# Modulation sums folded on VectorE and one small product instead of eight transposes

### Which function is being tuned?

```python
mod = (jax.nn.silu(c) @ ada_w[l] + ada_b[l]).reshape(B, N_SUBLAYERS, 3, D_MODEL)
shift, scale, gate = mod[:, :, 0], mod[:, :, 1], mod[:, :, 2]
h = modulate(rms_norm(x, norm_g[l, 0]), shift[:, 0], scale[:, 0])
x = x + 0.5 * gate[:, 0, None, :] * swiglu(h, ffn1_w_in[l], ffn1_w_out[l])
...
def modulate(h, shift, scale):
    return h * (1.0 + scale[:, None, :]) + shift[:, None, :]
```

### Which lines change?

VectorE now transposes the accumulator in 32x32 blocks and sums each row of each block, which leaves 128x32 numbers per group. One product with a constant matrix (ones where row and column agree modulo 32) adds the four quadrants of partitions, and ScalarE copies four pieces of 32x8 into the parameters. TensorE's products are put later in the order of tiles than its transposes were, the groups share one accumulator, and the multiply-adds of the late groups are dealt to the merge's tiles in another way.

```diff
+    c[:, K_FOLD:K_FOLD + P] = i % SUB == j % SUB
...
-        MOD_AT = {("v1", 4): 0, ("v1", 7): 1, ("conv1", 7): 2, ("nsa1", 5): 4, ("last", 0): 5}
-        SUM_AT = [1, 0, 1, 1, 0, 1]
-        X_BANK_FREE = {1: 6}
-        LATE_ADA = [0, 0, 1, 1, 1, 2, 1, 1, 1, 1, 1, 1, 1, 1, 1, 2, 1, 1, 1, 1, 1, 1, 1, 1]
+        MOD_AT = {("v1", 7): 0, ("conv1", 3): 1, ("nsa1", 1): 3, ("nsa1", 5): 4, ("last", 0): 5}
+        SUM_AT = [0, 1, 1, 1, 0, 1, 0, 1, 0]
+        LATE_ADA = [0, 0, 1, 1, 1, 1, 2, 1, 0, 2, 1, 0, 2, 1, 1, 2, 1, 0, 2, 1, 1, 2, 1, 0]
...
             def late_mods(g):
...
-                for j in range(8):
-                    mm = pe.transpose(PS[:, mod_bank(g, j), j % 4 * P:j % 4 * P + P], ADAC2[g % 2][:, j * P:j * P + P], ID)
-                mm.then_inc(sem("mod_sum"), 1)
+                pe.matmul(PS[:, 7, 0:P // SUB * KD], FOLD[:], QSUM[:, SUM_AT[g], :], start=True, stop=True).then_inc(sem("mod_sum"), 1)
...
             def mod_add(g, pl):
...
-                for j in range(8):
-                    m = PAR[:, MOD + 8 * g + j:MOD + 8 * g + j + 1] if pl.iters == 1 else PAR[:, ds(pl.i * 8 + (MOD + 8 * g + j), 1)]
-                    p = PS[:, mod_bank(g, j), j % 4 * P:j % 4 * P + P]
-                    e = act.activation(p, p, ACT.Copy, accum_out=m)
+                for q in range(P // SUB):
+                    r = slice(SUB * q, SUB * q + SUB)
+                    m = PAR[r, MOD + 8 * g:MOD + 8 * g + 8] if pl.iters == 1 else PAR[r, ds(pl.i * 8 + (MOD + 8 * g), 8)]
+                    e = copy(m, PS[r, 7, q:P // SUB * KD:P // SUB])
...
+            def quadrant_sums(turned, g):
+
+                return dve.tensor_reduce(QSUM[:, SUM_AT[g], :], turned[:].rearrange("p (b j) -> p b j", j=SUB), AX, ALU.add)
...
+                    if kt == 7:
+                        chained(ins)
+                        chained(dve.transpose(ADAT2[:], acc[:]))
+                        dve.wait_ge(sem("mod_sum"), g - 1)
+                        ins = quadrant_sums(ADAT2, g)
                     ins.then_inc(sem("ada_used"), 1)
```

More of the change, by code:

```diff
@@ L59 @@
 K_ALL = K_INV + 1
+K_FOLD = K_ALL
 def constants():
-    c = np.zeros((P, K_ALL), np.float32)
+    c = np.zeros((P, K_ALL + P), np.float32)
     r = np.arange(P)
@@ L206, in two_blocks @@
         ADAW = phase("ada_w", 66, [4, D])
-        ADAC = [phase("ada_sum0", 82.5, [D]), phase("ada_sum1", 86.5, [D])]
+        ADAC, ADAT = phase("ada_sum", 82.5, [D]), phase("ada_sum_blocks_T", 86.5, [D])
         ADAW2 = phase("late_ada_w", 48.25, [2, D])
-        ADAC2 = [phase("late_ada_sum0", 64.25, [D]), phase("late_ada_sum1", 68.25, [D])]
+        ADAC2, ADAT2 = phase("late_ada_sum", 64.25, [D]), phase("late_ada_sum_blocks_T", 68.25, [D])
+        QSUM = phase("quadrant_sums", 101.125, [2, P // SUB * KD])
         ROW = nc.alloc_sbuf_tensor_at("rows", [P, 4, T], F32, offset=DENSE)
@@ L247, in two_blocks @@
         OO, XX = phase("delta_o", 80, [DH, P]), phase("delta_x", 84, [DH, P])
-        GROW = phase("decay_sum_rows", 101.25, [P])
+        GROW = phase("decay_sum_rows", 101.125, [P])
+        FOLD = phase("fold_quadrants", 101.625, [P])
         LG = phase("decay_terms", 84, [DH, NT, P])
@@ L544, in half_tok @@
             return slice(256 * half, 256 * half + 256)
-        def mod_bank(g, j):
-            return 7 if j >= 4 else 6
         def first_bank(p, k):
@@ L640, in _ @@
             sp.dma_start(CST[:, K_CM:K_ALL], cst[:, K_CM:K_ALL]).then_inc(sem("biases_loaded"), 16)
+            sp.dma_start(FOLD[:], cst[:, K_FOLD:K_FOLD + P]).then_inc(sem("biases_loaded"), 16)
             def load_compress(k):
@@ L952, in later_rows_turned @@
             def later_rows_turned():
-                pe.wait_ge(sem("biases_loaded"), 16 * 17)
+                pe.wait_ge(sem("biases_loaded"), 16 * 18)
                 for tile, rows, to in ((1, N2, 128), (2, N3, 256), (3, 64, 384)):
@@ L986, in x_back @@
                     pe.wait_ge(x_ready, k - 2)
-                if k == 2:
-                    pe.wait_ge(sem("mod_added"), 1)
                 for n in range(NT):
@@ L1031, in mods @@
                     pl.at_least(pe, sem("mod_added"), g, 1)
-                if g in X_BANK_FREE:
-                    pe.wait_ge(x_ready, X_BANK_FREE[g])
-                for j in range(8):
-                    mm = pe.transpose(PS[:, mod_bank(g, j), j % 4 * P:j % 4 * P + P], ADAC[SUM_AT[g]][:, j * P:j * P + P], ID)
-                mm.then_inc(sem("mod_sum"), 1)
+                pe.matmul(PS[:, 7, 0:P // SUB * KD], FOLD[:], QSUM[:, SUM_AT[g], :], start=True, stop=True).then_inc(sem("mod_sum"), 1)
             def late_mods(g):
@@ L1042, in late_mods @@
                 if g == N_FIRST:
-                    pe.wait_ge(sem("pt_ready"), turned_by(63))
                     pe.wait_ge(sem("y_out"), NT)
-                for j in range(8):
-                    mm = pe.transpose(PS[:, mod_bank(g, j), j % 4 * P:j % 4 * P + P], ADAC2[g % 2][:, j * P:j * P + P], ID)
-                mm.then_inc(sem("mod_sum"), 1)
+                pe.matmul(PS[:, 7, 0:P // SUB * KD], FOLD[:], QSUM[:, SUM_AT[g], :], start=True, stop=True).then_inc(sem("mod_sum"), 1)
             def counted(s, base):
@@ L1974, in body @@
                            .then_inc(sem("conv_base"), 1)
-                        if k == 0:
+                        if k == 4:
                             mod_add(1, pl)
@@ L1999, in _ @@
                 split_hi(act, pl, k + AHEAD)
-                if k == 5:
-                    mod_add(0, pl)
                 if k % 4 == 3:
@@ L2012, in _ @@
             act.dma_start(x_away, XT[:].rearrange("p k t -> p (k t)")).then_inc(sem("x_moved"), 16)
+            mod_add(0, pl)
             conv_stage("conv1", 0)
@@ L2016, in _ @@
             tiles_ready(act, pl, 0)
-            act.wait_ge(sem("biases_loaded"), 16 * 17)
+            act.wait_ge(sem("biases_loaded"), 16 * 18)
             tile_used(act.activation(SMR[:], PS[:, pl.bank(0), :], ACT.Identity, bias=col(SMB)), pl, 0)
-            mod_add(3, pl)
             def log_gates(k):
@@ L2046, in _ @@
                 log_gates(k)
-                if k == 6:
-                    mod_add(4, pl)
+                if k in (2, 6):
+                    mod_add(3 if k == 2 else 4, pl)
             pl = Place("vsw1", 0)
@@ L2517, in late_ada @@
                     g, kt = N_FIRST + b // 8, b % 8
-                    acc = ADAC2[g % 2]
+                    acc = ADAC2
                     if kt:
@@ L2522, in late_ada @@
                     else:
-                        if g - 2 >= N_FIRST:
-                            dve.wait_ge(sem("mod_sum"), g - 1)
                         ins = ts(acc[:], ADAW2[:, b % 2, :], col(SILC), None, ALU.mult)
+                    if kt == 7:
[3 more added lines that the diff above has]
+                        ins = quadrant_sums(ADAT2, g)
                     ins.then_inc(sem("ada_used"), 1)
@@ L2532, in ada @@
                     g, kt = a // 8, a % 8
-                    acc = ADAC[SUM_AT[g]]
+                    acc = ADAC
                     if kt == 0:
-                        before = [q for q in range(g) if SUM_AT[q] == SUM_AT[g]]
-                        if before:
-                            pl.at_least(dve, sem("mod_sum"), before[-1] + 1, 2)
                         ins = ts(acc[:], ADAW[:, a % 4, :], col(SILC), None, ALU.mult)
@@ L2542, in ada @@
                         ins = stt(acc[:], ADAW[:, a % 4, :], col(SILC + kt), acc[:], ALU.mult, ALU.add)
+                    if kt == 7:
+                        chained(ins)
+                        chained(dve.transpose(ADAT[:], acc[:]))
+                        before = [q for q in range(g) if SUM_AT[q] == SUM_AT[g]]
+                        if before:
+                            pl.at_least(dve, sem("mod_sum"), before[-1] + 1, 1)
+                        ins = quadrant_sums(ADAT, g)
                     ins.then_inc(sem("ada_used"), 1)
@@ L2606, in body @@
                         dve.sem_inc(bank_free[pl.bank(k)], 1)
-                stage(name, 8 * 3, body)
+                stage(name, 8 * 3 + 2, body)
             def unit_lo(pl, name, per, k, dst, src, hi):
```

### What did one profiled run look like?

How to read it: one execution, slowest core, us unless ns; L and a number is a source line. 1 busy time by engine, 2 the same in 40 slices (tenths; PEclk the granted TensorE clock), 3 DMA queues, 4 the chain that set the end, 5 groups by cost and what they waited for, 6 DMA issues and landing times.

```text
span 1880.2 us, 25773 instructions
## 1 busy us (share of the span) xinstructions
PE 1860.8 (99%) x9438; PEld 1547.8 (82%) x9438; DVE 1013.2 (54%) x1468; ACT 758.5 (40%) x1456; POOL 231.2 (12%) x286
## 2 busy tenths in 40 slices
PE   8999999999999999999999999999999999999998
PEld 6888878777888888888889788888888888888887
DVE  6687566765576743333336866456434763333332
ACT  5445534565333532223225853335323342222332
POOL 1101041000010400000011345153000100000010
PEclk9999999999999999999999999999999999999999
DMA  9866523211476333333334333312334333333331
GB/s 322 278 183 209 178 62 105 69 36 50 134 243 199 91 93 97 100 91 104 102 86 124 119 96 86 84 28 68 103 96 145 99 96 94 98 96 93 104 94 53
DMA packets 334361, 216.59 MB, mean 115 GB/s; under 512 B 24237, under 2 KB 318330, under 8 KB 333630
## 3 DMA queue, kind: packets, MB, share of 16 engines
q1 hardware_dynamic: 322150, 170.93, 31.7%
q0 software_dynamic: 11504, 40.79, 6.5%
q10 hardware_dynamic: 616, 3.67, 0.5%
HBM read 206.54 MB, written 7.89 MB: 114 GB/s over the span
## 4 chain that ended last, share of the span: by engine, by line
PE 95%; DVE 3%; ACT 2%; issue 1%; DMA 0%; SPq 0%; DVEq 0%; ACTq 0%
PE psum L436 27%; PE psum L438 27%; PE psum L437 27%; PE psum L1669 2%; DVE delta_qkv_T L2499 1%; PE psum L1471 1%; PE psum L1501 1%; PE psum L1362 1%; PE psum L1378 1%; PE psum L1482 1%; PE psum L1562 1%; PE psum L1206 1%; PE psum L1205 1%; PE psum L1204 1%; PE psum L947 0%
## 5 line engine op out<-in xcount | busy, mean ns | idle before, releaser
L436 PE MATMUL psum<-act_hi,w_hi 128*128 128x512 f32 (+1 forms) x1632 | 650.4, 399 | 1.3 <-DVE act_lo L2499 0.8
L438 PE MATMUL psum<-act_hi,w_lo 128*128 128x512 f32 (+1 forms) x1632 | 633.2, 388 | 0.0
L437 PE MATMUL psum<-act_lo,w_hi 128*128 128x512 f32 (+1 forms) x1632 | 632.6, 388 | 0.0
L395 DVE TENSOR_TENSOR w_lo<-w_raw,w_hi 128x1024 fp32r<-128x1024 f32 x304 | 384.1, 1267 | 312.6 <-ACT w_hi L387 290.9
L387 ACT ACTIVATE w_hi<-w_raw 128x1024 fp32r<-128x1024 f32 x304 | 317.8, 1052 | 174.9 <-PE psum L438 166.5
L436 PEld LDWEIGHTS psum<-act_hi,w_hi 128*128 128x128 f32 x1632 | 306.7, 188 | 65.3 <-issue 4.6
L438 PEld LDWEIGHTS psum<-act_hi,w_lo 128*128 128x128 f32 x1632 | 306.5, 188 | 64.1
L437 PEld LDWEIGHTS psum<-act_lo,w_hi 128*128 128x128 f32 x1632 | 307.0, 188 | 59.8 <-issue 1.4
L436 PE MATMUL psum<-ffn_hi,w_hi 128*128 128x512 f32 (+1 forms) x396 | 145.8, 368 | 0.0
L438 PE MATMUL psum<-ffn_hi,w_lo 128*128 128x512 f32 (+1 forms) x396 | 144.8, 366 | 0.0
L437 PE MATMUL psum<-ffn_lo,w_hi 128*128 128x512 f32 (+1 forms) x396 | 144.8, 366 | 0.0
(11 more groups left out here) (408 smaller groups left out, 2353.9 us busy)
## 6 DMA issues: line engine op xcount, KB each, us to landing
w_raw<-in_ffn_w_in SPq DMA_DIRECT2D x88, 512.0 KB, 3.7
w_raw<-in_w_in SPq DMA_DIRECT2D x68, 512.0 KB, 3.8
w_raw<-in_mix_w_in SPq DMA_DIRECT2D x52, 512.0 KB, 3.7
ada_w<-in_ada_w POOLq DMA_DIRECT2D x48, 512.0 KB, 4.9
w_raw<-in_ffn_w_out SPq DMA_DIRECT2D x32, 512.0 KB, 3.7
late_ada_w<-in_ada_w POOLq DMA_DIRECT2D x24, 512.0 KB, 4.9
w_raw<-in_ffn_w_out SPq DMA_DIRECT2D x16, 384.0 KB, 3.2
w_raw<-in_w_branch_a SPq DMA_DIRECT2D x8, 512.0 KB, 5.3
```

The source lines that it names most:

```text
L395: dve.tensor_tensor(WLO[:, n % 4, :], RAW[:, n % 4, :], WHI[:, n % 4, :].bitcast(F32), ALU.subtract).then_inc(w_lo, 1)
L436: pe.matmul(out, whi, hhi, start=start, stop=False)
L437: pe.matmul(out, whi, hlo, start=False, stop=False)
L438: return pe.matmul(out, wlo, hhi, start=False, stop=stop)
```

### How fast was the old version?

| | us |
|---|---|
| median of three runs | 1884.0 |
| the profiled execution's own time | 1881.84 |
| its span in the trace | 1880.2 |
| TensorE busy | 1860.8 (99%) |
| VectorE busy | 1013.2 (54%) |
| ScalarE busy | 758.5 (40%) |
| GpSimd busy | 231.2 (12%) |

### What was expected?

TensorE was taken to bound the kernel, busy 1860.8 of 1880.2 us; 9.3 us of transposes out and 1.0 us of small products in gave 8.3 us less, with VectorE's 23 us hidden: 1876 us expected, between 1872 and 1884.

### Faster or slower?

The kernel needs nearly the same time, 0.28% more.

The changed kernel took 1889.4 us (median of 13 runs, 1887.2 to 1893.7) against 1884.0 us before in the same measurement: a ratio of 1.0028 with a 95% interval from 1.0021 to 1.0035. It is slower by about 5.4 us, where 8 us less had been forecast. The two traces are 11.9 us apart where the medians are 5.4 apart, so sizes taken from the pair are on the high side.

A forecast was written before the change was run, and what follows sets the result against it.

The forecast's parts named there:

- what leaves its queue comes off the time almost one for one: TensorE's queue: 9.3 us of transposes out, 1.0 us of products in, 8.3 us less if nothing new makes it wait.
- VectorE's two more instructions per group: VectorE, each modulation group: a transpose and a row sum, 2.6 us per group, 23 us in all, not reaching the end.
- the new deal only moves VectorE's work between tiles: In the merge: the new deal moves VectorE's work between tiles and no TensorE work; no cost was given.
- The sizes: Modulation groups: VectorE's additions 2.6 us per group; TensorE's small products 0.116 us each, about 1.0 us for nine.
- The strongest way to the other side: Second and third slices: TensorE waits out nine late VectorE bursts, about 1899 us; slower by over 0.2% had chance 0.07.
- the nine bursts: VectorE's added transpose and row sum for each of nine modulation groups, 2.6 us per burst, 23 us if all waited out.
- the busiest slices: The second and third slices, where VectorE is at 6 to 8 tenths and its bursts might delay the weights' low halves.

The follow-up runs named there:

- sums alone: Changed kernel with the three late groups' multiply-adds dealt to the merge's tiles as before, new sums kept: 1888.5 us against 1884.5, ratio 1.0021.
- the same 2.5 us on the other side of that point: Changed kernel with the old deal and the last late group's transpose and row sum behind VectorE's last low half: 1885.5 us, ratio 1.0007.

### Why was the prediction wrong?

**The main cause.** The forecast was 1876 us, between 1872 and 1884; the kernel took 1889.4 us. It lost time in the merge of the first block, where VectorE makes the low halves that TensorE needs next and had only 0.5 us of room: before the change the last one was ready at 599.07 us and TensorE came for it at 599.59. In the changed kernel TensorE waited 6.2 us there, 3.3 of them for that last low half. The change delays VectorE there in two ways, and each alone is enough. With the new deal alone put into the old kernel it took 1892.3 us against 1884.5; with the whole change but for the deal 1888.5. With the three late groups put back as they were, sums and deal, the kernel took 1880.8 us. And with nothing but 2.5 us of transposes that nobody reads ahead of VectorE's last low half the old kernel went from 1883.8 to 1888.4 us.

**That TensorE bounds the kernel, and that what leaves its queue comes off the time almost one for one.** Right for the six early groups: with them alone changed the ratio to before was 0.9980 (0.9970 to 0.9989), 3.7 us less (2.1 to 5.7), for 6.2 - 1.8 = 4.4 us of TensorE work taken away. In the three late groups 3.1 - 0.9 = 2.2 us were taken away and more than that given back.

**That VectorE's two more instructions per group would not reach the end.** This is the step that failed. That nobody would wait for them was read from 312.6 us that VectorE sat idle ahead of its largest group over the whole kernel, and from TensorE's list of waits, where none for the modulation stood. Neither says how much room there is in the merge. A wait of zero is the end of a scale: it looks the same with 0.5 us of room and with 50. The idle time of VectorE in the merge was waiting itself, 9.4 us of it for the late weights, so it was no spare time: work that follows on a load can't be put into the wait for that load. What the runs showed instead is VectorE's last low half 4.9 us later than before and 6.2 us of waits.

**That the new deal only moves VectorE's work between tiles.** It does move no TensorE work, but for VectorE it was put at nothing without a reason, and this is the second step that failed. Tiles got two blocks and the next tile a third, over two load buffers, so the third came as its load landed: VectorE's waits for the late weights went from 9.4 to 17.8 us with the deal alone. With the sums in place as well they were 12.9 us, and with the same changed kernel but for the three late sums 17.7, so some 5 of the 7.4 us of sums seem to have fallen into waits for the next load. That is a likely reason why the two costs don't add up: sums alone and deal alone each cost 6.5 to 8 us over what they were put into, both together 8.6 us over the kernel with only the early groups changed.

**The sizes.** VectorE's share was well judged: 1.25 us for a transpose and 1.22 us for a row sum, 2.5 us per group against an estimate of 2.6. The small product was not: it shows as two records of 0.15 us each, 0.30 us per group instead of the 0.116 us that 3.7 us over 32 gave. Those 32 were records too: the program makes 16 such products (four for each of four pieces), so that row already said 0.23 us. Nine cost 2.7 us and not 1.0, so the gain could at best have been about 6.6 us.

**The strongest way to the other side.** It had each of the nine bursts make VectorE late for a weight's low half, 23 us in all. VectorE late for a low half was the right kind of loss, but it was looked for at the busiest slices, early in the kernel. There, with VectorE at 6 to 8 tenths, all six bursts were absorbed: TensorE's waits for VectorE before the merge are 9.0 us in the changed kernel's trace and 9.2 before. It came where the profile showed VectorE at 5 to 7 tenths, but in a chain of loads, sums and products that ends just in time.

**What waits cost beyond themselves.** The changed kernel's two waits in the merge are 6.2 us in its trace, and windows right behind them ran at a lower granted clock, about 3.4 us more. Another 3.4 us, from 645 to 660 us, are not shown to come from the waits: the kernel with only the early groups changed lost 1.7 us in the same way there with a wait of 0.4 us, and the one with the old deal lost none there with 5.2 us of waits. Over its 13 executions the changed kernel's mean granted clock was 0.9962, against 0.9977 to 0.9981 in three measurements of the kernel before: about 3 to 3.6 us more lost to the clock, as an estimate (length times missing share). At 0.50, which is the lower level of 1.2 GHz, from 650 to 655 us in the changed kernel's trace and behind 24 products of one or two columns, products of 512 columns started 0.43 us apart and not 0.227 as shortly before. The Trainium skill, "TensorE: Matmul & The Clock Gate", section "Wait — 56ns, not 53.3ns?", gives 426.7 ns at 1.2 GHz and 215.7 ns at 2.4 GHz for products of 512 columns; the trace agrees with the first and lies 5% above the second.

**What stays open.** In the traced run 3.5 us of the loss lie further on, in the delta part of the second block. There TensorE waited 1.8 us for an inverse. The other 1.7 us are a lower clock ahead of that wait (0.66 from 1085 to 1090 us), which the old kernel with one load more showed too (0.75 and 0.91 from 1075 to 1085 us) while it took 1883.8 us, as before. All five traced kernels with small products for the late groups had this wait, of 1.8 to 2.2 us; the five others, the old kernel and the one with only the early groups changed among them, had none. The load of the folding matrix on SyncE was suspected and is not it: moved to ScalarE's queue the wait stayed at 1.9 us, and one load more in the old kernel brought none (1883.8 us against 1883.8). What makes one issue there take 1.65 us and not 0.62 was not found.

### What carries over to other kernels?

Before work is moved to an engine that "has time", find the place where another engine takes its results, and read the difference between the moment a result is ready and the moment it is fetched; no wait in the list only says that this difference isn't negative. An engine that sits idle for a load in the middle of a chain has no spare time for work that depends on that load. Where the work can go behind the last result that someone is waiting for, put it there: with the same 2.5 us on the other side of that point TensorE's wait of 4.2 us for that result was gone, and the time was about 2.6 us less, a difference not clear of the noise.

### What did the runs show that was not expected?

With 2.5 us of delay on VectorE, an engine busy for 54% of the time, the kernel took 4.6 us more (2.3 to 5.8); its trace has 2.5 us of waits. What the rest is was not found.

A lower clock in one trace is weak evidence for a cause. Behind the same 24 products of one or two columns, between 640 and 660 us, five of the ten traced kernels lost 1.7 to 3.4 us, among them the fastest, with 0.4 us of waits in the merge; the traced execution before ran them at 1.00. From 1075 to 1095 us eight of the ten lost some 1.7 us, all but the traced execution before and the kernel with only the early groups changed. What decides it was not found.

A 32x32 transpose of 128x1024 f32 took VectorE 1.25 us and a sum over the innermost 32 of as many numbers 1.22 us, no more than a multiply-add of that size (1.28 us).

One issue of a load on SyncE took 1.65 us instead of 0.62 in the changed kernel's delta part, with a transfer of instructions in the same stretch, and TensorE waited 1.8 us at the end of the chain behind it (some 44 us on GpSimd, 1120.7 to 1164.5).
